# Top-2 expert routing by the eight-largest and position instructions, with the accumulators set up inside the first batch

**Profiler page.** How to read it: one execution, slowest core, us unless ns; L and a number is a source line. 1 busy time by engine, 2 the same in 40 slices (tenths; PEclk the granted TensorE clock), 3 DMA queues, 4 the chain that set the end, 5 groups by cost and what they waited for, 6 DMA issues and landing times.

```text
span 1199.3 us, 11428 instructions
## 1 busy us (share of the span) xinstructions
PE 891.1 (74%) x5061; PEld 404.4 (34%) x5061; DVE 207.5 (17%) x481; ACT 109.6 (9%) x261; POOL 15.6 (1%) x35
## 2 busy tenths in 40 slices
PE   7999998665666667665699988997575667576654
PEld 5868453221111212221286744532121212121211
DVE  5544231000010101000113253311010101010102
ACT  1312110000000000000102232000000000000001
POOL 1000000000000000000010000000000000000000
PEclk9999979998988797988899999898888887878877
DMA  9943649999999999999996316599999999999995
GB/s 364 427 182 109 247 188 430 427 428 428 427 428 428 428 428 427 428 427 428 427 426 257 141 70 265 216 428 427 427 427 428 428 429 428 428 428 427 428 427 247
DMA packets 32485, 440.43 MB, mean 367 GB/s; under 512 B 4836, under 2 KB 5040, under 8 KB 5808
## 3 DMA queue, kind: packets, MB, share of 16 engines
q1 hardware_dynamic: 32128, 439.08, 87.3%
q10 hardware_dynamic: 304, 0.56, 0.1%
HBM read 438.58 MB, written 1.05 MB: 367 GB/s over the span
## 4 chain that ended last, share of the span: by engine, by line
DMA 59%; PE 35%; DVE 3%; issue 1%; ACT 1%; POOL 0%; POOLq 0%; DVEq 0%
DMA ring<-in_moe_slots 59%; PE bank L632 10%; PE bank L777 5%; PE bank L643 3%; PE bank L728 3%; PE bank L807 3%; PE bank L761 3%; PE bank L947 1%; PE bank L818 1%; PE bank L903 1%; PE bank L599 1%; PE bank L826 1%; PE bank L657 0%; PE bank L921 0%; DMA h<-in_x 0%
## 5 line engine op out<-in xcount | busy, mean ns | idle before, releaser
L777 PE MATMUL bank<-ring,arena 128*32 128x512 f32 x2016 | 285.6, 699 | 165.2 <-DMA ring<-in_moe_slots 165.2
L807 PE MATMUL bank<-ring,arena 128*32 128x512 f32 x992 | 149.7, 743 | 75.1 <-DMA ring<-in_moe_slots 65.5
L777 PEld LDWEIGHTS bank<-ring,arena 128*32 128x32 f32 x2016 | 59.9, 118 | 359.3 <-DMA ring<-in_moe_slots 232.0
L632 PE MATMUL bank<-xT,ring 128*128 128x256 f32 x576 | 126.6, 380 | 1.6 <-DVE xT L1255 1.5
L632 PEld LDWEIGHTS bank<-xT,ring 128*128 128x128 f32 x576 | 108.7, 190 | 16.9 <-issue 2.6
L807 PEld LDWEIGHTS bank<-ring,arena 128*32 128x32 f32 x992 | 31.7, 125 | 176.6 <-DMA ring<-in_moe_slots 102.0
L1545 DVE TENSOR_TENSOR arena<-bank,cols 128x512 f32<-128x512 f32 x32 | 22.1, 692 | 353.3 <-PE bank L761 353.3
L761 PEld LDWEIGHTS bank<-arena,xs 128*128 128x128 f32 x512 | 69.5, 219 | 30.4 <-issue 30.0
L761 PE MATMUL bank<-arena,xs 128*128 128x128 f32 x512 | 74.7, 308 | 1.9 <-DVE arena L1559 1.2
L818 PE MATMUL bank<-arena 128*128 128x512 f32 x128 | 63.1, 637 | 0.0
L1108 ACT ACTIVATE arena<-bank 128x512 f32<-128x512 f32 x16 | 9.6, 597 | 569.5 <-PE bank L777 569.5
(11 more groups left out here) (232 smaller groups left out, 465.3 us busy)
## 6 DMA issues: line engine op xcount, KB each, us to landing
ring<-in_moe_slots SPq DMA_DIRECT2D x188, 2048.0 KB, 40.6
ring<-in_mixer_slots SPq DMA_DIRECT2D x16, 2048.0 KB, 36.6
arena<-in_moe_slots SPq DMA_DIRECT2D x4, 2048.0 KB, 10.5
h<-in_x SPq DMA_DIRECT2D x2, 512.0 KB, 4.2
out<-xs SPq DMA_DIRECT2D x2, 512.0 KB, 2.6
arena<-in_final_norm_g ACTq DMA_DIRECT2D x1, 512.0 KB, 3.3
w_route<-in_route_weights SPq DMA_DIRECT2D x1, 288.0 KB, 13.0
w_block<-in_block_weights SPq DMA_DIRECT2D x4, 64.0 KB, 13.7
```

Source lines behind the costliest of these rows:

```text
L632: ins = pe.matmul(bank_of(name)[:, c * S:(c + 1) * S], w[:, k, n:n + P], xT[:, k, :], start=(k == 0), stop=(k == KT - 1))
L777: ins = pe.matmul(hy[half][e * CAP:(e + 1) * CAP, :], xg[buf][:, n, e * CAP:(e + 1) * CAP], slot_e(base + n)[:, e, half * HALF:(half + 1) ...
L807: ins = pe.matmul(hy[half][e * CAP:(e + 1) * CAP, :], hT[:, n, e * CAP:(e + 1) * CAP], slot_e(base + j)[:, e, half * HALF:(half + 1) * HAL ...
```

**Timings so far.**

| what | value |
| --- | --- |
| time, median of 3 runs (range) | 1202.21 us (1201.53 to 1204.88) |
| profiled execution: its time, its span | 1201.02 us, 1199.3 us |
| busy in the span | PE 891.1 us, weight loads 404.4 us, DVE 207.5 us, ACT 109.6 us, POOL 15.6 us |
| chain that ended last | DMA 59%, PE 35%, DVE 3%, issue 1%, ACT 1% |
| DMA over the span | 440.43 MB, mean 367 GB/s |
| DVE from the router's logits to the picks | layer 0: 152.50 to 157.63 us; layer 1: 748.10 to 753.23 us |
| first part of it, up to the mask's start (L1490) | layer 0: 152.50 to 154.14 us |
| DVE after the rank product, layer 0 | L1504 at 159.86, L1507 at 160.12, L1530 (`places`) at 160.35 us |
| first gather, layer 0, and the first 8 up steps | 160.97 us for 6.65 us (32 records); 167.62 us for 13.87 us |
| later gather piece, layer 0 (32 records) | 182.47 us for 3.82 us |
| PE's first waits for weights after routing | layer 0: 28.34 us from 204.15; layer 1: 20.71 us from 791.20 |

**Computes.**

```python
def hierarchical_moe(xn, w_group, b_group, w_expert, b_expert, w_up, w_down):
    t = xn.reshape(B * S, D)
    group_logits = t @ w_group + b_group                       # 4 groups
    group_prob = softmax(group_logits)
    g_idx = argmax(group_logits)
    g_weight = group_prob[g_idx]
    e_logits = (t @ w_expert + b_expert).reshape(-1, 4, 8)     # 8 experts in a group
    in_group = e_logits[g_idx]
    top_logits, top_idx = lax.top_k(in_group, 2)
    top_w = softmax(top_logits) * g_weight
    gates = one_hot(g_idx * 8 + top_idx, 32) weighted by top_w
    for e in range(32):
        h = t @ w_up[e]
        h = silu(h[:, :512]) * h[:, 512:]
        y = y + gates[:, e:e + 1] * (h @ w_down[e])
```

**Change tried.** Two things are changed. First, the choice of the two experts: the masks `m1`, `m2` with their comparisons, priorities and reductions are replaced by one instruction per tile that returns the eight largest of the 32 masked logits (`dve.max`), one that returns their positions (`dve.max_index`), and one comparison of positions with expert numbers for both picks at once. The group mask is inverted so that it can be applied in one instruction, the subtraction for the group's exponentials is no longer waited for, ranks are counted from 1, and the subtraction of 1 and the memset behind it go away. Second, the four products that zero `acc` stand no longer before the rank product but inside the first batch, one behind each of its up steps 1 to 4.

```diff
@@ -6,6 +6,7 @@
 
 F32 = mybir.dt.float32
 I32 = mybir.dt.int32
+U32 = mybir.dt.uint32
 ALU = mybir.AluOpType
 ACT = mybir.ActivationFunctionType
 AX = mybir.AxisListType
@@ -149,7 +150,9 @@
         upto = sb("upto", [P, P])
         ones = sb("ones", [P, P])
         slot_no = sb("slot_no", [P, CAP])
-        prio = sb("prio", [P, NE])
+        prio = sb("prio", [P, NG])
+        expert_no = sb("expert_no", [P, NE])
+        top8_no = sb("top8_no", [P, TT, 8], U32)
         zrow = sb("zrow", [1, P])
         w_gate = sb("w_gate", [P, KT, 2 * MH])
         w_route = sb("w_route", [P, LAYERS, KT, NG + NE])
@@ -209,12 +212,11 @@
         lg = view(1536, TT, NG + NE)
         mg = view(1608, TT, NG)
         el = view(1616, TT, NE)
-        m1 = view(1680, TT, NE)
-        m2 = view(1744, TT, NE)
-        tmp = view(1808, TT, NE)
+        picks = view(1680, TT, 2, NE)
+        top8 = view(1808, TT, 8)
         both = view(1872, TT, NE)
-        rankm = view(1936, TT, NE + EB)
-        gates = view(2008, TT, NE + EB)
+        rankm = view(1936, TT, NE)
+        gates = view(2008, TT, NE)
         extra = view(2080, TT, NE)
         rs = view(2144, 64)
         rs2 = view(2208, TT, NG)
@@ -500,9 +502,11 @@
                                pattern=[[1, P]], channel_multiplier=-1)
             pool.affine_select(out=upto[:, :], in_=ones[:, :], compare_op=ALU.is_ge, fill=0.0, base=0,
                                pattern=[[1, P]], channel_multiplier=-1)
-            pool.iota(slot_no[:, :], pattern=[[1, CAP]], base=0, channel_multiplier=0,
+            pool.iota(slot_no[:, :], pattern=[[1, CAP]], base=1, channel_multiplier=0,
                       allow_small_or_imprecise_dtypes=True)
-            pool.iota(prio[:, :], pattern=[[-1, NE]], base=NE, channel_multiplier=0,
+            pool.iota(expert_no[:, :], pattern=[[1, NE]], base=0, channel_multiplier=0,
+                      allow_small_or_imprecise_dtypes=True)
+            pool.iota(prio[:, :], pattern=[[-1, NG]], base=NG, channel_multiplier=0,
                       allow_small_or_imprecise_dtypes=True)
             pool.memset(zrow[:, :], 0.0).then_inc(consts_ready, 1)
             n_roots = [0]
@@ -778,6 +782,10 @@
                                             slot_e(base + n)[:, e, half * HALF:(half + 1) * HALF],
                                             start=(n == 0), stop=(n == KT - 1), skip_group_check=True)
                     ins.then_inc(steps_done, 1)
+                    if batch == 0 and n in (1, 2, 3, 4):
+                        pe.wait_ge(squares, 4 * (2 * layer + 2))
+                        pe.matmul(acc[n - 1][:, :], zrow[:, :], h[0:1, 0, 0:HALF], start=True, stop=False,
+                                  skip_group_check=True)
                     if n == (KT - 1 if batch == 0 else 1):
 
                         pe.wait_ge(selg_ready, b + 1)
@@ -820,10 +828,6 @@
 
             def experts(layer):
 
-                pe.wait_ge(squares, 4 * (2 * layer + 2))
-
-                for a in acc:
-                    pe.matmul(a[:, :], zrow[:, :], h[0:1, 0, 0:HALF], start=True, stop=False, skip_group_check=True)
                 name = f"rank{layer}"
                 wait_free(pe, name)
                 pe.wait_ge(picked, layer + 1)
@@ -1455,15 +1459,6 @@
             def bc(v, n):
                 return v.broadcast_to([P, TT, n])
 
-            def first_max(mask, values, best, n):
-
-                for t in range(TT):
-                    ins = dve.scalar_tensor_tensor(out=mask[:, t, :], in0=values[:, t, :], scalar=best[:, t, :],
-                                                   in1=prio[:, 0:n], op0=ALU.is_equal, op1=ALU.mult)
-                link(ins)
-                link(dve.tensor_reduce(rs2[:, :, 2], mask, AX.X, ALU.max))
-                link(dve.tensor_tensor(mask, mask, bc(rs2[:, :, 2:3], n), ALU.is_equal))
-
             def route(layer):
                 name = f"router{layer}"
                 wait_full(dve, name)
@@ -1471,7 +1466,7 @@
                     dve.wait_ge(params_loaded, 16 * N_PARAMS)
                 ex = rs[:, 0:10].rearrange("p (t n) -> p t n", t=TT)
                 eo = rs[:, 10:20].rearrange("p (t n) -> p t n", t=TT)
-                best, best2 = rs2[:, :, 0:1], rs2[:, :, 1:2]
+                best = rs2[:, :, 0:1]
                 for t in range(TT):
                     at = t * (NG + NE)
                     ins = dve.scalar_tensor_tensor(out=lg[:, t, :], in0=bank_of(name)[:, at:at + NG + NE],
@@ -1481,30 +1476,37 @@
                 wait_read(dve, name)
                 gl = lg[:, :, 0:NG]
                 link(dve.tensor_reduce(rs2[:, :, 0], gl, AX.X, ALU.max))
-                link(dve.tensor_tensor(ex[:, :, 0:NG], gl, bc(best, NG), ALU.subtract))
-                first_max(mg, gl, best, NG)
-
-                mg_e = mg.unsqueeze(3).broadcast_to([P, TT, NG, EPG])
+                dve.tensor_tensor(ex[:, :, 0:NG], gl, bc(best, NG), ALU.subtract)
+
+                for t in range(TT):
+                    ins = dve.scalar_tensor_tensor(out=mg[:, t, :], in0=gl[:, t, :], scalar=best[:, t, :],
+                                                   in1=prio[:, :], op0=ALU.is_equal, op1=ALU.mult)
+                link(ins)
+                link(dve.tensor_reduce(rs2[:, :, 2], mg, AX.X, ALU.max))
+                link(dve.tensor_tensor(mg, mg, bc(rs2[:, :, 2:3], NG), ALU.not_equal))
+
                 el4 = el.rearrange("p t (g e) -> p t g e", g=NG)
-                tmp4 = tmp.rearrange("p t (g e) -> p t g e", g=NG)
-                link(dve.tensor_scalar(tmp4, mg_e, 1.0, 1e30, ALU.subtract, ALU.mult))
-                link(dve.tensor_tensor(el4, lg[:, :, NG:].rearrange("p t (g e) -> p t g e", g=NG), tmp4, ALU.add))
-                link(dve.tensor_reduce(rs2[:, :, 0], el, AX.X, ALU.max))
-                first_max(m1, el, best, NE)
-                link(dve.scalar_tensor_tensor(out=el, in0=m1, scalar=-3e30, in1=el, op0=ALU.mult, op1=ALU.add))
-                link(dve.tensor_reduce(rs2[:, :, 1], el, AX.X, ALU.max))
-                dve.tensor_tensor(ex[:, :, NG], rs2[:, :, 1], rs2[:, :, 0], ALU.subtract).then_inc(route_arg, 1)
-                first_max(m2, el, best2, NE)
-                dve.tensor_tensor(both, m1, m2, ALU.add).then_inc(picked, 1)
-                link(dve.memset(rankm[:, :, NE:], -1.0))
+                link(dve.scalar_tensor_tensor(out=el4, in0=mg.unsqueeze(3).broadcast_to([P, TT, NG, EPG]), scalar=-1e30,
+                                              in1=lg[:, :, NG:].rearrange("p t (g e) -> p t g e", g=NG),
+                                              op0=ALU.mult, op1=ALU.add))
+
+                for t in range(TT):
+                    ins = dve.max(out=top8[:, t, :], in_=el[:, t, :])
+                link(ins)
+                for t in range(TT):
+                    ins = dve.max_index(out=top8_no[:, t, :], in_max=top8[:, t, :], in_values=el[:, t, :])
+                link(ins)
+                link(dve.tensor_tensor(picks, expert_no[:, :].unsqueeze(1).unsqueeze(1).broadcast_to([P, TT, 2, NE]),
+                                       top8_no[:, :, 0:2].unsqueeze(3).broadcast_to([P, TT, 2, NE]), ALU.is_equal))
+                dve.tensor_tensor(both, picks[:, :, 0, :], picks[:, :, 1, :], ALU.add).then_inc(picked, 1)
+                dve.tensor_tensor(ex[:, :, NG], top8[:, :, 1], top8[:, :, 0], ALU.subtract).then_inc(route_arg, 1)
 
                 name = f"rank{layer}"
                 wait_full(dve, name)
                 rank = bank_of(name)[:, 0:TT * NE].rearrange("p (t n) -> p t n", t=TT)
-                free(dve.scalar_tensor_tensor(out=el, in0=rank, scalar=1.0, in1=both, op0=ALU.add, op1=ALU.mult),
+                free(dve.scalar_tensor_tensor(out=rankm, in0=rank, scalar=1.0, in1=both, op0=ALU.add, op1=ALU.mult),
                      name)
                 wait_read(dve, name)
-                link(dve.tensor_scalar(rankm[:, :, 0:NE], el, 1.0, None, ALU.subtract))
                 places(0, layer * NB)
 
                 name = f"total{layer}"
@@ -1517,11 +1519,11 @@
                 link(dve.tensor_tensor(rs2[:, :, 0], rs2[:, :, 0], rs2[:, :, 1], ALU.mult))
                 link(dve.reciprocal(rs2[:, :, 0], rs2[:, :, 0]))
                 link(dve.tensor_tensor(rs2[:, :, 1], rs2[:, :, 0], eo[:, :, NG], ALU.mult))
-                link(dve.tensor_tensor(m1, m1, bc(best, NE), ALU.mult))
-                link(dve.tensor_tensor(m2, m2, bc(best2, NE), ALU.mult))
-                link(dve.tensor_tensor(gates[:, :, 0:NE], m1, m2, ALU.add))
-                link(dve.tensor_scalar(el, el, CAP + 0.5, None, ALU.is_gt))
-                link(dve.tensor_tensor(extra, el, gates[:, :, 0:NE], ALU.mult))
+                link(dve.tensor_tensor(picks, picks, rs2[:, :, 0:2].unsqueeze(3).broadcast_to([P, TT, 2, NE]),
+                                       ALU.mult))
+                link(dve.tensor_tensor(gates, picks[:, :, 0, :], picks[:, :, 1, :], ALU.add))
```

(2 more changed lines are left out.)

**Forecast.** After routing the expert-weight stream at 428 GB/s bounds the kernel, its loads waiting for the first expert step. Gains of 2.1 us in each layer plus 0.9 in layer 0 make 5.1 us: 1197.1 us, range 1193.5 to 1200.8.

**Outcome.** Run time stayed within half a per cent, down by 0.4%.

| | time, us | runs | ratio to before, 95% interval |
| --- | --- | --- | --- |
| before | 1202.28 (1199.56 to 1204.88) | 6 | |
| after | 1197.3 (1196.65 to 1198.24) | 6 | 0.996 (0.9946 to 0.9973) |

The kernel became 5.0 us faster; 5.1 were forecast, to 1197.1 us. The profiled execution after took 1197.48 us, its span is 1195.6 us.

The account below looks back on a forecast made before the run.

Parts of the forecast that it names:

- The main cause: Start of both layers' experts: loads wait for the first expert step; bringing it forward brings the end forward.
- Choosing the experts: Routing on VectorE: seven instructions, 1.7 us, replace fourteen; with 0.1 for the subtraction, 1.9 us less a layer.
- the 0.42 assumed for them: Routing on VectorE: estimate for a pair of maxima or position searches, from another pair of 128x32 instructions; 0.45 with handover.
- its 3.49 us for them: Routing on VectorE before the change: group mask to sum of both picks, 154.14 to 157.63, counted as fourteen instructions.
- The link removed behind the rank product: After the rank, in each layer: one link of 0.23 us goes.
- The zeroing ahead of the rank product in layer 0: Layer 0: rank product started at 158.68, behind the accumulators' products, instead of 157.63; another 0.9 us gained.
- The three terms: Choosing the experts 1.9 and the link 0.23, together 2.1 us a layer, and 0.9 in layer 0; sum 5.1 us.
- The moved products cost nothing at the end: First batch: the zeroing products moved there add nothing to the kernel's time.
- one of its reasons: Experts, after the first batch: TensorE later waits over 20 us for weights; the other reason was slot releases ahead of loads.
- The clock: Gather and first step: if TensorE's clock returns later, they lose up to 2.7 us a layer and nothing is gained.
- the case in which the clock holds: Gather and first step: TensorE's clock holds, up to 2 us a layer more are won.
- The forecast's slow case: Routing: maximum and position instructions over 1 us each, four a layer, and clock later; about 1206 us, slower 0.06.

Follow-up runs that it names:

- after, second profile: The kernel after, unchanged, timed and profiled again beside the kernel before: 1197.18 us (8 runs), ratio 0.9958 (0.9941 to 0.9974).

**Why the prediction was right.**

**The main cause.** The loads of expert weights stand still until TensorE has done the first expert step of a layer, and are the limit from there on; the change brings that step forward in both layers. In layer 0 the next load was issued 1.9 us behind the first expert product before and after, at 169.54 and at 163.19 us. The stretch from routing's first instruction to the first expert product, both layers together, was 28.94 us before and 22.96 and 23.24 us in two profiles after, and the time fell from 1202.28 to 1197.3 us. That the gain arrives is seen in what lies behind the first expert product: the experts of a layer take the same time in every profile, however early they start, except where TensorE's clock was low at their end. The kernels that were run (all times in us):

| kernel | stretch, both layers | ratio to before | experts, layer 0 | mixer between | experts, layer 1 |
| --- | --- | --- | --- | --- | --- |
| after, routing 3.08 us longer in each layer | 29.62 | 1.0004 | 434.63 | 145.69 | 433.08 |
| before | 28.94 | 1 | 434.78 | 145.70 | 433.04 |
| after, zeroing put back ahead of the rank product | 26.82 | 0.999 | 434.87 | 148.33 | 435.00 * |
| before, zeroing moved into the first batch | 26.13 | 0.9982 | 436.33 * | 144.07 | 434.99 * |
| after, first profile | 22.96 | 0.996 | 436.49 * | 148.90 | 433.02 |
| after, second profile | 23.24 | 0.9958 | 434.89 | 148.22 | 433.23 |
| after, without any zeroing products | 23.15 | 0.9947 | 434.70 | 145.69 | 434.75 * |
| after, TensorE kept busy during routing | 17.15 | 0.9923 | 434.77 | 148.26 | 434.92 * |

Experts are counted in layer 0 from their first product to the next mixer's first, in layer 1 to the start of VectorE's last instruction; the mixer from there to routing. Where a star stands the granted clock was 0.73 to 0.76 in the last down step and scatter of that layer, and elsewhere 1.00. In the chain of the kernel before, the two ends of layer 0's experts are:

```profile
167.62 13.87 PE bank L777 x128
...
602.40 27.86 PE bank L632 x128
```

**Choosing the experts: 1.9 us a layer forecast, 2.02 came.** VectorE took 5.13 us from the logits to the picks before and 3.11 after, in both layers. The two maxima took 0.29 us together, below the 0.42 assumed for them, and the two position searches 0.42 us with their value loads. The old form had fifteen instructions from the group mask to the sum, one more than the forecast counted; its 3.49 us for them are right.

**The link removed behind the rank product: 0.23 us a layer forecast, 0.09 and 0.05 came.** This term was mis-sized. VectorE did save the instruction (the slot comparison starts 0.26 us behind the rank's reading, before 0.49), but then the gather waited for another read. After the change the reduction of the totals begins at 155.11 us, having waited 0.17 us for TensorE, and the gather starts at 155.39 behind it, although the comparison had ended at 154.95.

**The zeroing ahead of the rank product in layer 0: 0.9 us forecast, 0.90 came.** Rank product and picks were 1.05 us apart before and 0.15 after. The three terms make 2 x 2.02 + 0.14 + 0.90 = 5.1 us, and the measured gain is 5.0. That they meet so closely is partly luck: the interval of the gain runs from 3.2 to 6.5 us, and in the two profiles after the stretch shrank by 6.0 and 5.7 us, since the gather was shorter too. The split shows that the halves need each other: in layer 0 four products of one row, at half clock, took 6.4 us beside routing. With the shorter routing alone the picks were there at 154.78 us and the rank product started at 157.90; the kernel took 1200.9 us, ratio 0.999 (0.9976 to 1.0003). With the zeroing moved alone it took 1199.78 us. By the start of the rank product the halves alone bring 1.4 us (nothing in layer 0, 1.5 in layer 1) and 0.9 us; both at once bring 4.95 us.

**The moved products cost nothing at the end: borne out, though one of its reasons was misread.** They take 1.05 us each in the first batch. Without them the kernel took 1196.22 us, ratio 0.9947 (0.9927 to 0.9967), which does not stand clear of 0.996. The traces bound the cost: where the clock was 1.00 at the layer's end, the experts of layer 0 took 434.63 to 434.89 us with the moved products inside and 434.70 to 434.87 without, and those of layer 1 433.02 to 433.23 with them and 433.04 without, so at most 0.2 us of the 4.2 that the products take. The forecast gave as a reason that TensorE later waits over 20 us for weights, from the chain's 28.34 us at 204.15 and 20.71 us at 791.20. These are loads that the chain follows. From 204.15 to 232.50 us in the kernel before TensorE was busy for 20.96 of 28.35 us, and it waited for weights twice, 2.6 and 2.0 us. Such waits are short but many: 58 of them in layer 0's experts, 120.6 us in all. With the products inside the first batch they came to 107.4 to 117.1 us in five profiles, which fits with the products being taken out of waits and not added to the time.

**The clock: a doubt in the forecast, that neither helped nor hurt much here.** It was feared that an idle TensorE would get its clock back later. The gather, the same work everywhere, took 6.65 and 6.33 us before, 5.88 and 6.21 after, and 6.42 and 5.95 in the second profile after; over all runs without extra work on TensorE it lay between 5.41 and 6.65 us. So the zeroing products had not kept the clock up, and without them it came back no later: in routing it was 0.56 and 0.74 with them (layers 0 and 1), 0.96 and 0.53 without. The four gathers behind zeroing products took 6.34 us in the mean, the ten without 6.04; with values that far apart a real difference of some tenths is neither shown nor excluded. The Trainium skill, "TensorE: Matmul & The Clock Gate", section "What's actually happening", says that the throttled state is the default and activity releases it, and that when this happens varies from run to run; the spread of the gathers agrees with this. Activity of any kind did not release it, though: TensorE was busy without a gap with the one-row products in layer 0's routing before the change, at a granted clock of 0.56. The prediction put the case in which the clock holds at up to 2 us a layer more. In this kernel it did not hold; with three products of full height during routing it did: the clock was 1.00, the gather 3.8 us, the stretch 2.9 to 3.0 us shorter in each layer, more than the 2 put in, as rank product to gather fell from 2.2 to 1.5 us too. The kernel took 1193.21 us, 4.0 less than the kernel after beside it. The forecast's slow case, 1206 us with instructions of over 1 us each, did not arise; by its own terms it would have been nearer 1209 us (6.2 more for the instructions, 5.4 for the clock, less the 5.1).

**What stays open.** By the ratios the time follows the stretch by some eight tenths (from 28.94 to 17.15, 11.8 us, the time fell by 0.0077 of 1201, 9.2 us). That can't be told from all of it: the interval of the last kernel in the table, 0.9897 to 0.9948, stands for 6 to 12 us. In single profiles the difference can be named, and it is TensorE's clock elsewhere. A low clock at the end of a layer's experts goes with 1.4 to 2.0 us more (the stars above). The mixer between the layers took from 144.07 to 148.90 us. In seven of the eight profiles its first 97.6 us were the same, and the rest took 46.5 us at a granted clock of 0.96, 48.1 at 0.93 and 50.6 to 50.7 at 0.87; in the first profile after, its first 128 products too took 30.68 us instead of 27.86. What decides the clock there wasn't tried. All four mixers of over 148 us are of kernels with the new routing, but two more of these took 145.69, so whether the change has a part in it stays open. The span of one profile, 3.7 us less, holds all of this and is therefore a worse measure than the medians.

**What to carry to other kernels.**

Look for the one step that lets a standing stream of loads go on; there small instructions of 0.2 us count in full, while 4.2 us of TensorE's work a layer behind it cost at most 0.2 us here. When two engines reach such a point within a microsecond of each other, shortening one alone can bring almost nothing (ratio 0.999 here); shorten both, and move work without a deadline behind the point. Before asking for fewer instructions there, read the granted clock of that stretch: keeping it up was worth 4.0 us here by medians of 4 and 8 runs, nearly as much as the whole change. And read a long transfer in the chain as the load that is followed, not as idle time of TensorE: that stands in the waits.

**What the runs showed that was not expected.**

- The zeroing products, one row of zeros each, do not hold TensorE's clock; products of full height do. Whether the one row or the zeros make the difference was not tried. Before the change layer 0's routing had TensorE busy all the time with them and a granted clock of 0.56, that is 1.2 GHz for most of it; with three products of 128 rows in the same place, 2.6 us of work, it stayed at 1.00 (2.4 GHz) there and through the gather, and 4.0 us were won (4 runs).
- The eight largest of 32 values on 128 partitions took 0.15 us a tile, less than the 0.21 us of a comparison with a scalar on the same tile, and a position search with its value load was not longer than one such comparison.
